# Sparse attention heads in pairs, one of each key group: scores in two row groups, outputs transposed in two column groups

## The edit

Heads are taken in pairs (i, i + 4), one of each key group. A score event `ns2` issues two matmuls, one on rows 0 to 63 and one on rows 64 to 127, into two banks of bank_d. The output event `no2` now has the values as weights (64 columns) and the transposed scores as moving operand (128 columns), with the pair's two heads in the lower and the upper 64 output partitions of one bank of bank_a; ScalarE copies the 128x384 result, three transposes (`noT`) bring it back to token-major form, and VectorE scales all of it in one operation, sums the three branches and applies the gate. There are four score buffers and four of transposed scores instead of three and two; masks move into memory of the compressed branch's weights, so the causal mask can load earlier. The events of the sparse attention and some others (the order of knT, ncT, projections and loads) are placed anew in the fixed lists, which are not shown here. In the new TensorE list, the part with the pairs reads:

```diff
-AHEAD = 3
+AHEAD = 4
...
-ON_A = ("E", "Z", "V", "Dc", "nh", "npT", "ncT")
-ON_D = ("G", "U", "W", "KS", "S", "RS", "RS2", "RO", "AT", "O", "nkv", "ncs", "ns", "no")
+ON_A = ("E", "Z", "V", "Dc", "nh", "npT", "ncT", "no2")
+ON_D = ("G", "U", "W", "KS", "S", "RS", "RS2", "RO", "AT", "O", "nkv", "ncs", "ns", "noT")
 ON_T = ("turn", "vwT", "knT", "qT", "qnT", "qdT", "RkT", "RqT", "nqT", "oT", "mT")
 
 
+def banks_of(ev):
+
+    if ev[0] == "ns2":
+        return [("ns", 2 * ev[1] + side, ev[2]) for side in range(2)]
+    return [ev]
+
+
 def numbered(kinds):
-    return {ev: n for n, ev in enumerate(ev for ev in ORDER["pe"] if ev[0] in kinds)}
+    return {ev: n for n, ev in enumerate(b for ev in ORDER["pe"] for b in banks_of(ev) if b[0] in kinds)}
 
 
...
-        cmp_pt = room(3 * NMAT * P, NH, P)
-        sel_mask = room(4 * NMAT * P, 2, S)
-        scores = [room(n, S + WINK) for n in (0, S + WINK, 5 * NMAT * P)]
-        p_t = room(2 * (S + WINK), 2, 11, P)
-        causal = room(3 * NMAT * P + S, S)
+        scores = [room(n * (S + WINK), S + WINK) for n in range(AHEAD)]
+        p_t = room(AHEAD * (S + WINK), AHEAD, 11, P)
+        sel_mask = w1[:].rearrange("p l n -> p (l n)").rearrange("p (g n) -> p g n", g=2)
+        key_room = kv_c[:].rearrange("p c t n -> p (c t n)")
+        causal, cmp_pt = key_room[:, 0:S], key_room[:, S:S + NH * P].rearrange("p (h n) -> p h n", h=NH)
+
...
+        o_t, o_parts = part(9 * HS, 2, 3, P), part(10 * HS + 2 * P, 3 * P)
...
                 elif kind == "nload2":
-                    sp.wait_ge(d_full, D_AT["U", NT - 1, len(LEVELS) - 1] + 1)
-                    sp.wait_ge(a_full, A_AT["V", NT - 1] + 1)
+                    sp.wait_ge(a_full, max(A_AT["nh", c] for c in range(2)) + 1)
                     sp.dma_start(causal, io["causal"]).then_inc(mask_loaded, 16)
...
                     last.then_inc(a_full, 1)
-                elif kind == "ns":
-                    e, q = ev[1:]
-                    bank = take_d(ev)
+                elif kind == "ns2":
+                    i, q = ev[1:]
+                    banks = [take_d(score) for score in banks_of(ev)]
                     pe.wait_ge(t_free_act, T_FREED[T_AT["nqT",]])
-                    rows = slice(64 * (e // 4), 64 * (e // 4) + 64)
-                    keys = kw_t[rows] if q == 2 else ks_t[rows, q * HS:(q + 1) * HS]
-                    mm(bank[:, 0:WINK if q == 2 else HS], nq_t[rows, e % 4], keys, start=True, stop=True).then_inc(d_full, 1)
+                    for g in range(2):
+                        rows = slice(64 * g, 64 * g + 64)
+                        keys = kw_t[rows] if q == 2 else ks_t[rows, q * HS:(q + 1) * HS]
+                        mm(banks[g][:, 0:WINK if q == 2 else HS], nq_t[rows, i], keys, start=True, stop=True).then_inc(d_full, 1)
                 elif kind == "npT":
                     e, q = ev[1:]
                     bank = take_a(ev)
...
                     for j in range(4 * q, min(4 * q + 4, 11)):
                         last = nc.tensor.transpose(bank[:, (j - 4 * q) * P:(j - 4 * q + 1) * P], scores[e % AHEAD][:, j * P:(j + 1) * P], ident[:])
                     last.then_inc(a_full, 1)
-                elif kind == "no":
-                    e = ev[1]
-                    g = e // 4
-                    cols = slice(g * DH, (g + 1) * DH)
+                elif kind == "no2":
+                    i = ev[1]
+                    bank = take_a(ev)
+                    pe.wait_ge(a_free, max(A_AT[k] for g in range(2) for k in (*(("npT", 2 * i + g, q) for q in range(3)), ("ncT", g))) + 1)
+                    pe.wait_ge(t_free_act, T_FREED[T_AT["vwT",]])
+
+                    def out_t(b, left, right, first, last):
+                        return mm(bank[64 * g:64 * g + 64, b * P:(b + 1) * P], left, right, start=first, stop=last, skip_group_check=True)
+
+                    for j in range(8):
+                        for g in range(2):
+                            out_t(0, vs[:, j, g * DH:(g + 1) * DH], p_t[:, (2 * i + g) % AHEAD, j], j == 0, j == 7)
+                    for j in range(3):
+                        for g in range(2):
+                            out_t(1, vw_t[:, j, g * DH:(g + 1) * DH], p_t[:, (2 * i + g) % AHEAD, 8 + j], j == 0, j == 2)
+                    for g in range(2):
+                        last = out_t(2, vc[0:NC, g * DH:(g + 1) * DH], cmp_pt[0:NC, 4 * g + i], True, True)
+                    last.then_inc(a_full, 1)
+                elif kind == "noT":
+                    i = ev[1]
                     bank = take_d(ev)
-                    pe.wait_ge(a_free, max(A_AT["npT", e, 2], A_AT["ncT", g]) + 1)
-                    pe.wait_ge(t_free_act, T_FREED[T_AT["vwT",]])
-                    for j in range(8):
-                        mm(bank[:, 0:DH], p_t[:, e % 2, j], vs[:, j, cols], start=j == 0, stop=j == 7)
-                    for j in range(3):
-                        mm(bank[:, DH:2 * DH], p_t[:, e % 2, 8 + j], vw_t[:, j, cols], start=j == 0, stop=j == 2)
-                    mm(bank[:, 2 * DH:3 * DH], cmp_pt[0:NC, e], vc[0:NC, cols], start=True, stop=True).then_inc(d_full, 1)
+                    pe.wait_ge(a_free, A_AT["no2", i] + 1)
+                    for b in range(3):
+                        last = nc.tensor.transpose(bank[:, b * P:(b + 1) * P], o_t[:, i % 2, b], ident[:])
+                    last.then_inc(d_full, 1)
                 elif kind == "oT":
-                    pe.wait_ge(mix_ready[ev[1]], NH if ev[1] == 2 else 1)
+                    pe.wait_ge(mix_ready[ev[1]], NH // 2 if ev[1] == 2 else 1)
                     turn(ev, [o_mix[ev[1]][:, h * P:(h + 1) * P] for h in range(HEADS)])
                 elif kind == "mT":
                     pe.wait_ge(mixed_ready, 5 + ev[1])
...
                     act.wait_ge(max_ready, e + 1)
                     for b, cols in enumerate((slice(0, S), slice(S, S + WINK))):
                         act.activation(scores[s][:, cols], scores[s][:, cols], ACT.Exp, bias=n_nmax[:, s, b:b + 1], scale=SCALE,
-                                       accum_out=n_sum[:, e, b:b + 1]).then_inc(exp_done, 1)
+                                       accum_out=n_sum[:, 4 * (e % 2) + e // 2, b:b + 1]).then_inc(exp_done, 1)
                 elif kind == "npT":
                     e, q = ev[1:]
                     n = min(4, 11 - 4 * q)
                     act.wait_ge(a_full, A_AT[ev] + 1)
-                    if e >= 2:
-                        act.wait_ge(d_full, D_AT["no", e - 2] + 1)
-                    act.activation(flat(p_t[:, e % 2, 4 * q:4 * q + n]), a_bank(ev)[:, 0:n * P], ACT.Copy).then_inc(a_free, 1)
+                    if e >= AHEAD:
+                        act.wait_ge(a_full, A_AT["no2", e // 2 - AHEAD // 2] + 1)
+                    act.activation(flat(p_t[:, e % AHEAD, 4 * q:4 * q + n]), a_bank(ev)[:, 0:n * P], ACT.Copy).then_inc(a_free, 1)
+                elif kind == "no2":
+                    i = ev[1]
+                    if i >= 2:
+                        act.wait_ge(d_full, D_AT["noT", i - 2] + 1)
+                    act.wait_ge(a_full, A_AT[ev] + 1)
+                    act.activation(flat(o_t[:, i % 2]), a_bank(ev)[:, 0:3 * P], ACT.Copy).then_inc(a_free, 1)
                 elif kind == "oT":
                     act.wait_ge(t_full, T_AT[ev] + 1)
                     act.activation(flat(o_hi[:]), bank_t[:], ACT.Copy).then_inc(o_hi_done, 1)
...
                     s = e % AHEAD
                     dve.wait_ge(d_full, D_AT[ev] + 1)
                     if e >= AHEAD:
-                        dve.wait_ge(a_full, A_AT["npT", e - AHEAD, 2] + 1)
+                        dve.wait_ge(a_full, max(A_AT["npT", e - AHEAD, p] for p in range(3)) + 1)
+                    else:
+                        dve.wait_ge(a_full, A_AT["V", NT - 1] + 1)
                     if q == 2:
                         dve.wait_ge(nsa_consts_loaded, 16 * len(nsa_consts))
                         mask, cols = win_mask, slice(S, S + WINK)
                     else:
-                        dve.wait_ge(mask_ready, e // 4 + 1)
+                        dve.wait_ge(mask_ready, e % 2 + 1)
                         cols = slice(q * HS, (q + 1) * HS)
-                        mask = sel_mask[:, e // 4, cols]
+                        mask = sel_mask[:, e % 2, cols]
                     dve.tensor_tensor_reduce(scores[s][:, cols], d_bank(ev)[:, 0:cols.stop - cols.start], mask, 1.0, -3e38, ALU.add, ALU.max,
                                              n_max[:, s, q:q + 1]).then_inc(d_free, 1)
                 elif kind == "nmax":
...
                     dve.wait_ge(d_free, max(D_AT["ns", e, q] for q in range(3)) + 1)
                     st.chain(dve.tensor_tensor(n_max[:, s, 1:2], n_max[:, s, 0:1], n_max[:, s, 1:2], ALU.max))
                     dve.tensor_scalar(n_nmax[:, s], n_max[:, s, 1:3], -SCALE, None, ALU.mult).then_inc(max_ready, 1)
-                elif kind == "no":
-                    e = ev[1]
```

(82 more changed lines are left out.)

## The program it belongs to

```python
s_cmp = jnp.einsum('bsghd,bcgd->bghsc', qg, kc_b) * scale
p_cmp = jnp.where(cmp_mask, jax.nn.softmax(jnp.where(cmp_mask, s_cmp, NEG), axis=-1), 0.0)
o_cmp = jnp.einsum('bghsc,bcgd->bsghd', p_cmp, vc_b)
...
s = jnp.einsum('bgqhd,bgqnld->bghqnl', q_c, k_g) * scale      # selected blocks
pr = jax.nn.softmax(s, axis=-1)
...
s_w = jnp.einsum('bnqghd,bnkgd->bnghqk', qb, kwin) * scale    # sliding window
p_w = jax.nn.softmax(jnp.where(wmask, s_w, NEG), axis=-1)
...
o = gts[..., 0:1] * o_cmp + gts[..., 1:2] * o_slc + gts[..., 2:3] * o_win
return o.reshape(B, S, NSA_HEADS * dk)
```

## Where the time went without the edit

| what | value |
|---|---|
| time before, median of 3 runs | 593.13 us (590.11 to 595.95) |
| the profiled execution | 593.67 us |
| span of its slowest core | 591.9 us (8 cores: 580.4 to 591.9) |
| TensorE matmul (PE) busy | 537.8 us, 91% |
| TensorE weight load (PEld) busy | 459.9 us, 78% |
| VectorE (DVE) busy | 412.9 us, 70% |
| ScalarE (ACT) busy | 293.8 us, 50% |
| GpSimd (POOL) busy | 87.4 us, 15% |

### One profiled run, no edit

The page is one execution under the profiler, slowest core; times in us unless marked ns, Lnnn a source line. Parts: engine busy times, 40 slices in busy tenths (PEclk is TensorE's granted clock), DMA queues, the critical chain, the costliest instruction groups (busy, mean ns, idle before and its releaser), DMA issues.

```text
span 591.9 us, 8700 instructions; the slowest of 8 cores (580.4 to 591.9 us)
## 1 busy us (share of the span) xinstructions
PE 537.8 (91%) x3337; PEld 459.9 (78%) x3337; DVE 412.9 (70%) x779; ACT 293.8 (50%) x413; POOL 87.4 (15%) x103
## 2 busy tenths in 40 slices
PE   2999989989889999989989999979978999999785
PEld 2979868869889889767989899957756567778563
DVE  3357897389543557998489362668899978775884
ACT  4445647132331434656231231567775798964441
POOL 2000160403420020350165210002003000000000
PEclk9999999988999999989999999989989999999978
DMA  8492222535730222212562602778767768214751
GB/s 218 99 299 72 73 71 72 125 107 108 196 90 2 72 71 74 83 59 72 161 179 72 142 1 72 226 243 277 242 188 261 243 187 324 73 50 131 239 176 47
DMA packets 46921, 81.29 MB, mean 137 GB/s; under 512 B 26912, under 2 KB 27936, under 8 KB 46496
## 3 DMA queue, kind: packets, MB, share of 16 engines
q1 hardware_dynamic: 46880, 80.73, 44.6%
HBM read 77.57 MB, written 3.15 MB: 136 GB/s over the span
## 4 chain that ended last, share of the span: by engine, by line
PE 48%; DVE 20%; issue 18%; ACT 6%; DMA 5%; POOL 2%; SPq 0%; DVEq 0%; ACTq 0%
PE acc L713 11%; PE acc L715 10%; PE acc L714 10%; DMA w_raw_sb<-units 4%; DVE w_lo_sb L1277 3%; PE bank_d L993 3%; DVE steps_sb L1371 3%; DVE steps_sb L1369 3%; PE bank_d L1009 2%; PE bank_a L999 2%; PE bank_t L736 2%; DVE mg_sb L1299 1%; DVE x_lo_sb L1277 1%; ACT w_hi_sb L1110 1%; DMA x_raw_sb<-x_t 1%
## 5 line engine op out<-in xcount | busy, mean ns | idle before, releaser
L1277 DVE TENSOR_TENSOR w_lo_sb<-w_raw_sb,w_hi_sb 128x1024 fp32r<-128x1024 f32 x90 | 114.9, 1294 | 48.3 <-ACT w_hi_sb L1110 47.3
L713 PE MATMUL acc<-w_hi_sb,x_hi_sb 128*128 128x256 f32 (+2 forms) x378 | 119.6, 316 | 16.5 <-DVE x_lo_sb L1268 11.2
L1110 ACT ACTIVATE w_hi_sb<-w_raw_sb 128x1024 fp32r<-128x1024 f32 x90 | 93.6, 1054 | 69.8 <-DMA w_raw_sb<-units 56.4
L714 PE MATMUL acc<-w_lo_sb,x_hi_sb 128*128 128x256 f32 (+2 forms) x378 | 115.6, 306 | 0.0
L715 PE MATMUL acc<-w_hi_sb,x_lo_sb 128*128 128x256 f32 (+2 forms) x378 | 115.5, 306 | 0.0
L713 PEld LDWEIGHTS acc<-w_hi_sb,x_hi_sb 128*128 128x128 f32 x378 | 75.2, 199 | 23.2 <-issue 12.6
L713 PE MATMUL acc<-x_hi_sb,w_hi_sb 128*128 128x512 f32 (+2 forms) x224 | 89.1, 398 | 0.0
L715 PE MATMUL acc<-x_hi_sb,w_lo_sb 128*128 128x512 f32 (+2 forms) x224 | 84.2, 376 | 0.0
L714 PE MATMUL acc<-x_lo_sb,w_hi_sb 128*128 128x512 f32 (+2 forms) x224 | 83.9, 375 | 0.0
L714 PEld LDWEIGHTS acc<-w_lo_sb,x_hi_sb 128*128 128x128 f32 x378 | 75.2, 199 | 2.6 <-issue 0.5
L715 PEld LDWEIGHTS acc<-w_hi_sb,x_lo_sb 128*128 128x128 f32 x378 | 75.0, 198 | 2.6
(11 more groups left out here) (312 smaller groups left out, 899.4 us busy)
## 6 DMA issues: line engine op xcount, KB each, us to landing
w_raw_sb<-units SPq DMA_DIRECT2D x48, 512.0 KB, 5.0
w_raw_sb<-halves SPq DMA_DIRECT2D x42, 512.0 KB, 5.0
x_raw_sb<-halves SPq DMA_DIRECT2D x32, 512.0 KB, 4.9
x_raw_sb<-x_t SPq DMA_DIRECT2D x8, 512.0 KB, 7.2
w_sb<-w SPq DMA_DIRECT2D x2, 1024.0 KB, 6.7
nsa_dram<-stage_sb SPq DMA_DIRECT2D x4, 256.0 KB, 4.1
kv_c_sb<-nsa_dram SPq DMA_DIRECT2D x16, 64.0 KB, 4.0
inv_dram<-steps_sb SPq DMA_DIRECT2D x4, 256.0 KB, 3.6
```

Source lines behind the costliest of these rows:

```text
L713: mm(dst, left_hi, right_hi, start=first, stop=False, skip_group_check=True)
L714: mm(dst, left_hi, right_lo, start=False, stop=False, skip_group_check=True)
L1110: act.activation(w_h, w_r, ACT.Copy).then_inc(w_hi_done, 1)
L1277: dve.tensor_tensor(w_l, w_r, w_h.bitcast(F32), ALU.subtract).then_inc(w_split, 1)
```

## Timing with the edit

Faster: a run takes 2.9% less time than it did.

The changed kernel takes 576.29 us (median of 4 runs, 575.23 to 577.00) against 593.48 us: 17.2 us less, a ratio of 0.9713 with a 95% interval of 0.9662 to 0.9763. In some executions the cores of a die run slower, whatever the kernel: ratios leave these executions out, medians do not. The page of the profiled execution of the changed kernel (its own time 576.33 us): the span, busy us with share and instructions, and the chain that ended last by engine.

A forecast was written before the change was run, and what follows sets the result against it. The prediction took TensorE to bound the kernel between 440 and 550 us (busy 107.6 of 110 us). Scores saving 11 us and outputs 6 us gave about 17 us, about 12 expected to arrive: 581 us, range 574 to 591.

The forecast's parts named there:

- The main cause: Between 440 and 550 us: TensorE bounds the kernel, and paired matmuls on different row or column groups stream at once.
- The term of the scores: Score matmuls on TensorE: pairs of row groups streaming at once halve about 22 us, 11 us saved.
- The term of the outputs: Output matmuls of head pairs on TensorE: overlapping column groups save 1.5 us a pair, 6 us in all.
- the way to the other side: Column groups take turns, outputs cost 7 us more, VectorE and weight splits swallow most of the scores' 11 us: about 595 us.
- 12 of 17 us: Whole kernel: of about 17 us that TensorE loses, about 12 us were expected to come off the time.
- waits for split weights: Above all before 500 us: with VectorE at about 82 us and TensorE at 91, these waits come back.
- the longer chain of the last pair: Last head pair: ScalarE's new copy and the transposition lengthen its chain by 1 to 2 us.

## Review

### Why the prediction was right, and where its sizes were off

The forecast was 581 us, with a range of 574 to 591 and a chance of 0.74 of faster by over 1%; measured were 576.29 us, 2.9% faster. Point by point:

**The main cause: matmuls of different groups run at once.** The forecast said that pairs on two row groups, and pairs on two column groups, would stream together, and that TensorE bounds the stretch. This holds. With both score matmuls of a pair put on the same 64 rows and both heads' output matmuls on the same 64 output partitions, all else as in the changed kernel, the kernel took 588.36 us instead of 576.29: the two overlaps are worth 12.1 us of the 17.2 (13.2 by the ratios to the kernel before, 0.9935 and 0.9713). A pair of 512-column score matmuls takes 1.06 us on two row groups and 1.91 on one; an output event of 48 records takes 2.91 us on two column groups and 5.53 on one.

**The term of the scores was nearly right.** 11 us of TensorE work were forecast. The 8 pairs of 512 columns save 8 x 0.85 = 6.8 us. A pair of 384 columns takes 0.84 us against 1.48 on one row group, so four save 2.6 us. Together 9.4 us.

**The term of the outputs was mis-sized.** The forecast priced a record of 128 columns at 0.14 us, from the transposes, hence 3.4 us for a pair's output event with overlap and 0.8 us for transposing back, 1.5 us saved per pair and 6 us in all. Measured: 2.91 / 48 = 0.061 us per record with overlap, 0.115 without, and 0.25 us for transposing back, as a transpose leaves one record and not two. That is 5.70 - 3.16 = 2.54 us per pair, 10.2 us in all. The price of 0.14 us came from the length of the record of seven transposes, 0.98 us, whose end is modelled; to the next start it is 0.91 us, 0.13 each. Start to start, a matmul record takes 0.11 to 0.12 us in either form when nothing overlaps: 24 records with 128-column weights and 64 moving columns in 2.85 us before, 48 with 64-column weights and 128 moving columns in 5.53 us on one column group.

The weight loads are not the reason, although they got shorter. The loads of the output lines before and after, and those of the score transposes (ns min, median, max):

```profile
L1009 PEld LDWEIGHTS bank_d<-vs_sb,area_sb x128: 186/192/192, 492.1 to 547.4; 128*128 128x128 f32 x128
```

```profile
L1017 PEld LDWEIGHTS bank_a<-area_sb,vs_sb x128: 133/137/137, 484.5 to 535.1; 128*64 128x64 f32 x128
L1008 PEld LDWEIGHTS bank_a<-ident_sb,area_sb x88: 137/141/146, 473.9 to 531.8; 128*128 128x128 f32 x88
```

A weight of 64 columns loads in 137 ns, one of 128 in 192 ns in the outputs before, but in 141 ns in the transposes. The Trainium skill, "TensorE: Matmul & The Clock Gate", section LDWEIGHTS (loading the stationary operand), says that the load's time goes with the number of columns. The outputs agree in direction, the transposes do not, and the distance between matmuls did not follow the loads.

The Trainium skill, "TensorEngine Tiling (Array Packing)", section Performance Considerations, recommends this very exchange of stationary and moving operand with two column tiles where the moving operand has 64 columns. Its overview gives up to 2 times where one dimension is 64 or less, as a theoretical figure. Here it is 5.70 to 2.91 us, 1.96 times, without the transposes back. The overlap does nearly all of that: without it the exchanged form costs 5.53 + 0.25 us, against 5.70.

**So the way to the other side was mis-sized too.** The forecast had the output part 7 us dearer if column groups took turns, and about 595 us. Column groups that take turns would have cost 4 x 0.08 = 0.3 us of TensorE work, and with the row groups in turn as well the kernel still took only 588.36 us.

**Less of the overlaps' saving arrived than TensorE gained, as forecast, but the reason given for it is not the one that shows.** The forecast took 12 of 17 us. By the prices above the overlaps save 10.5 + 9.4 = 19.9 us of TensorE work, and they moved the time by 12.1 to 13.2 us, 0.6 to 0.7 us for each. In the stretch that holds the sparse attention, on the slowest cores, it is 12.5 us of time for 16.9 us of work, 0.74 for each. From the kernel before to the changed one it is 17.3 us for 18.9, as the rest of the change took idle time away (below). The forecast expected the loss as waits for split weights, with VectorE close behind ahead of 500 us. TensorE's waits for VectorE's low parts are about the same everywhere: 11.0 us in the kernel before, 11.1 in the changed kernel without overlap, 10.5 in the changed kernel (11.1, 9.8 and 10.7 on average over the cores). What comes with the overlaps is 3.3 us of waiting at the transposes of the scores, on every core, for ScalarE's exponentials and its copies of transposed scores; the changed kernel without overlap has none of it. Ahead of the exponentials ScalarE waited only 0.2 us for VectorE (4.2 us in the kernel before). From 485 us on, where the forecast saw VectorE loose and named no other limit, ScalarE is busy 44.2 of 48 us in the changed kernel. This is read from waits; no run made ScalarE faster or slower. The 1 to 2 us that the forecast set aside for the longer chain of the last pair do not show: TensorE waits neither ahead of the transposes back (L1033) nor ahead of the transpose of the finished output.

VectorE is a partial limit all the same, and was before. 48 added VectorE operations (19.8 us, on whose results nothing waits) cost 1.0% in the changed kernel and 1.0% in the kernel before (598.23 us), 0.3 us of time for each us of work.

**The step that was missing.** The forecast gave the rest of the change no gain. Without any overlap the changed kernel is still 0.65% (0.33 to 0.97%) faster than the kernel before, some 4 us, although TensorE's work for a pair of heads is then the same. In the stretch TensorE idles 2.8 us less (17.3 to 14.5): the waits for the low part of finished branch outputs (`o_lo`) fall from 3.8 to 2.1 us, the one for ScalarE's copy ahead of a transpose into bank_t from 4.3 to 2.2. Its work there is 2.0 us less, at a granted clock of 0.99 instead of 0.98. VectorE does 2.7 us less (171.5 to 168.7 us, by one scaling and one reduction for a pair); at 0.3 us each, as the added load cost, that is 0.8 us, an estimate. So most of it belongs to the new order of the lists, the fourth score buffer, the further buffers of transposed scores or the earlier causal mask; no run separates these.

**Why the number came out 5 us too high.** The overlaps are worth 12.1 to 13.2 us, and the forecast took 12 for them. That this agrees so well is in part luck: 4 us of work too little for the outputs stood against 2 us too much for the scores and, by these prices, a smaller share that arrives. What the forecast lacked is the 4 to 5 us of the rest of the change.

### What to carry to other kernels

Where two independent matmuls each use 64 rows or 64 columns of TensorE, issue them next to each other on different row or column groups: here that nearly halved the time of both kinds, and no other engine does more than 0.4 us more work in the stretch. Swapping weights and moving operand for that is worth it by the overlap alone; price it from one start to the next, not by the length of records. Then ask which engine is next, stage by stage: of each us that TensorE gave up by the overlaps, 0.6 to 0.7 arrived, and the new waits were for ScalarE (busy 92% of the later part of the stretch), not for VectorE, which the averages pointed to.

### What was not expected of the hardware

- Blocks on different column groups overlap at their border even when they are issued one after the other. With all matmuls of one head ahead of all of the other, an output event took 4.28 us, between 2.91 (alternating) and 5.53 (one column group): ordering alone takes only half of the overlap away.
- These 5.5 us of TensorE work per core hardly show in the time over all runs, 576.25 us (ratio 0.9733, interval 0.9700 to 0.9767). The stretch of the slowest core in the profiled execution got 4.3 us longer, but that execution was the slowest of its four (578.97 us; the others 575.86 to 576.36), and 1.5 us of the 4.3 were lost ahead of the first pair of scores (88.9 us into the stretch, against 87.4), where the edit changes nothing. Over all cores and executions the mean span of a core rose by 1.6 us (568.2 to 569.8). Why it is no more stays open.
